# Hybrid diffusion backbone on one core: scan decays clamped on ScalarE, modulation in plain float32 on four column groups, the experts' first low parts moved to VectorE

**Trace summary.** One profiled execution on the slowest core, in us unless ns is written; L12 is line 12 of the kernel. 1 busy time (PEld: TensorE's weight loads), 2 busy tenths in 40 slices (PEclk: granted clock), 3 DMA queues, 4 the chain that ended last, 5 costly groups with the idle time before them and its releaser, 6 DMA issues. The chain is left out here.

```text
span 3141.8 us, 31642 instructions
## 1 busy us (share of the span) xinstructions
PE 2601.5 (83%) x12180; PEld 1989.4 (63%) x12180; DVE 1989.0 (63%) x2162; ACT 1552.8 (49%) x1757; POOL 804.5 (26%) x342
## 2 busy tenths in 40 slices
PE   6959878759997778569999998284997499999993
PEld 2338666547885446558888886273445388888882
DVE  6841587533224773768988775627664688887773
ACT  5631252221113552347777775323552177777772
POOL 0000055010001110235665553000000355655531
PEclk9969766879999889679999999596999599999996
DMA  8930021111224112449999994401001589999992
GB/s 306 368 113 22 23 91 51 54 54 67 88 54 77 16 11 94 178 164 382 370 368 381 372 372 187 181 28 40 1 1 64 188 323 356 367 379 370 359 351 99
DMA packets 167063, 578.74 MB, mean 184 GB/s; under 512 B 45044, under 2 KB 59996, under 8 KB 117756
## 3 DMA queue, kind: packets, MB, share of 16 engines
q1 hardware_dynamic: 147839, 555.65, 48.7%
q0 software_dynamic: 19072, 21.05, 2.0%
HBM read 579.13 MB, written 43.63 MB: 198 GB/s over the span
## 5 line engine op out<-in xcount | busy, mean ns | idle before, releaser
L1963 ACT ACTIVATE expert_parts<-expert_raw 128x2048 fp32r<-128x2048 f32 x374 | 714.3, 1921 | 150.3 <-PE ps L1797 150.0
L1856 DVE TENSOR_TENSOR expert_parts<-expert_raw,expert_parts 128x2048 fp32r<-128x2048 f32 x310 | 752.1, 2466 | 46.5 <-ACT expert_parts L1963 46.5
L1797 PE MATMUL ps<-expert_parts,expert_rows_T 128*128 128x512 f32 x3072 | 746.4, 398 | 4.7 <-DVE expert_rows_T L2015 4.7
L1797 PEld LDWEIGHTS ps<-expert_parts,expert_rows_T 128*128 128x128 f32 x3072 | 574.6, 189 | 140.4 <-DVE expert_rows_T L2015 5.5
L1797 PE MATMUL ps<-expert_parts,expert_hidden_T 128*128 128x512 f32 x1536 | 365.9, 394 | 7.5 <-issue 7.5
L1797 PEld LDWEIGHTS ps<-expert_parts,expert_hidden_T 128*128 128x128 f32 x1536 | 292.1, 190 | 70.9 <-issue 7.9
L1856 POOL TENSOR_TENSOR expert_parts<-expert_raw,expert_parts 128x2048 fp32r<-128x2048 f32 x64 | 304.8, 4762 | 22.4 <-ACT expert_parts L1963 20.6
L1819 POOL DMA_INDIRECT pairs<-expert_rows,misc x64 | 112.1, 1752 | 503.5 <-ACT expert_rows L1983 503.5
L1813 POOL DMA_INDIRECT expert_rows<-rows,misc x64 | 175.5, 2743 | 78.4 <-DVE misc L1698 36.7
L399 PE MATMUL ps<-const,work 128*128 128x128 f32 x224 | 53.5, 419 | 137.7 <-DVE work L373 92.5
L1797 PE MATMUL ps<-mod_parts,cond_parts 128*2 128x512 f32 x576 | 137.6, 402 | 17.9 <-DVE mod_parts L544 17.9
(11 more groups left out here) (342 smaller groups left out, 4581.5 us busy)
## 6 DMA issues: line engine op xcount, KB each, us to landing
expert_raw<-in_moe_w_gate_dram SPq DMA_DIRECT2D x128, 1024.0 KB, 6.9
expert_raw<-in_moe_w_up_dram SPq DMA_DIRECT2D x128, 1024.0 KB, 7.4
expert_raw<-in_moe_w_down_dram SPq DMA_DIRECT2D x128, 1024.0 KB, 8.1
mod_raw<-in_w_mod_dram SPq DMA_DIRECT2D x48, 1024.0 KB, 6.5
naqkv_raw<-in_ab_w_in_dram SPq DMA_DIRECT2D x24, 512.0 KB, 3.7
work<-pairs SPq DMA_DIRECT2D x20, 512.0 KB, 9.2
work<-cums SPq DMA_DIRECT2D x24, 384.0 KB, 4.4
work<-mods SPq DMA_DIRECT2D x12, 512.0 KB, 8.3
```

What stands on the lines that cost most here:

```text
L1797: mm = pe.matmul(out, stat[a], move[b], start=(first and i == 0), stop=(last and i == 2))
L1856: return eng.tensor_tensor(r["low"][i % SPLIT], r["raw"][i % RAW], r["high"][i % SPLIT].bitcast(F32), ALU.subtract)
L1963: act.activation(r["high"][i % SPLIT], r["raw"][i % RAW], ACT.Copy).then_inc(hi_ok, 1)
```

**Timings so far.**

| | us |
|---|---|
| median of 3 runs (lowest, highest) | 3143.61 (3143.24, 3146.08) |
| the profiled execution, its own time | 3143.55 |
| its span, first to last instruction | 3141.8 |
| modulation stage, with its set-up | 5.1 to 168.8 |
| norm of layer 0 | 168.8 to 210 |
| scan, diagonal part | 409.5 to 517 |
| router of layer 0, of layer 1 | 1314 to 1362, 2455 to 2501 |
| experts of layer 0, of layer 1 | 1363 to 1924, 2501 to 3094 |

**Reference program.**

```python
# modulation: from SiLU(c) and SiLU(c_ctx), two vectors of 1024, per layer 6 rows of 1024
mod = silu(cond) @ w_mod[layer] + b_mod[layer]      # w_mod (2, 1024, 6144): 12 x 4 MB

# layer 0, chunked scan (chunks of 128 tokens, 16 heads, 2 directions)
a_cum = cumsum(dt * a)
decay = exp(where(tri, a_cum[l] - a_cum[s], -inf))  # 128 x 128 per head, chunk, direction
cb = einsum('cln,csn->cls', C, B)                   # per group of 8 heads
y_diag = einsum('cls,csp->clp', cb * decay, x * dt)

# MoE, both layers: 32 experts, sigmoid router, one group of 4, the best 2 of it
hid = silu(x @ w_gate[e]) * (x @ w_up[e]); y = hid @ w_down[e]    # 6 MB of weights each
```

**Patch.**

1. **Modulation.** The weights are used as they come, in plain float32, with no high and low parts: 48 pieces are now 128 rows by 2048 columns (8 KB per partition), in 9 slots. Per piece PE does four matmuls of 512 columns whose results go to partitions 0, 32, 64 and 96 of four PSUM banks, so each uses another 32 columns of the array. The bias comes in 8 transfers of 2 KB runs. Results are stored in groups of four transfers as they are ready. x and ctx, and the gain and shift rows of the first norm, are loaded between the pieces, and squares, roots and gains of that norm are computed here (`prepared=True` leaves them out of `norm_stage`).
2. **Scan.** POOL's mask goes. ACT computes Relu(u - cum), which is never negative, in six 128x128 instructions, waits for its own results, and takes one Exp of the negative over 128x768; where the mask stood, the decay is now at most 1, and C.B is masked instead: DVE makes four masked copies (2 groups by 2 directions, multiplied by a triangle of ones) in place of two plain ones. One small copy of the sums (`u0`) is added to the conv stage.
3. **Router and experts.** POOL's five low parts and SP's five loads leave the router stage. DVE makes the five low parts in the experts stage, three ahead of the split of the first rows and two behind; SP loads pieces 7 to 11 there, each behind a low part.

```diff
 def modulation_stage(k):
+    CH, J, I = 512, 4, 2 * MOD // 2048
+    pieces = [(i, kk) for i in range(I) for kk in range(KD)]
...
+            for c, (i, kk) in enumerate(pieces):
+                pe.wait_ge(w_in[c % R], 16 * (c // R + 1))
...
+                for j in range(J):
+                    pe.matmul(k.ps[32 * j:32 * j + 2, i % 2 * J + j, :], c_cols[:, kk:16:8],
+                              slots[c % R][:, j * CH:(j + 1) * CH], start=(kk == 0), stop=(kk == KD - 1)).then_inc(used, 1)
...
 def ssd_diagonal_stage(k, v):
-                pool.tensor_tensor(tile, tile, mask, ALU.add).then_inc(masked, 1)
...
-                act.wait_ge(masked, u + 1)
+                act.wait_ge(v["cum_in"][u % NB], 16 * (u // NB + 1))
                 for t in range(NT):
                     part = decay[u % NB][:, t * P:(t + 1) * P]
-                    e = act.activation(part, part, ACT.Exp, bias=v["nac"][:, t, 16 * d + h:16 * d + h + 1])
-                e.then_inc(decayed, 1)
+                    act.activation(part, part, ACT.Relu, bias=v["u0"][:, t, 16 * d + h:16 * d + h + 1], scale=-1.0)\
+                        .then_inc(held, 1)
+                act.wait_ge(held, NT * (u + 1))
+                act.activation(decay[u % NB], decay[u % NB], ACT.Exp, scale=-1.0).then_inc(decayed, 1)
...
 def router_stage(k, layer, T, r):
-            for i in range(RAW, RAW + SPLIT):
-                sp.wait_ge(lo_g, i - RAW + 1)
-                load_piece(k, layer, r, sp, i, seq[i])
...
-            for i in range(SPLIT):
-                pool.wait_ge(hi_ok, i + 1)
-                pool.tensor_tensor(r["low"][i], r["raw"][i], r["high"][i].bitcast(F32), ALU.subtract).then_inc(lo_g, 1)
...
 def experts_stage(k, layer, T, r):
-            for i in range(RAW + SPLIT, len(seq)):
+            for i in range(RAW, len(seq)):
                 wait_low(sp, i - RAW)
                 load_piece(k, layer, r, sp, i, seq[i])
...
+            low("wg", 0, 0)
+            low("wg", 0, 1)
+            low("wu", 0, 0)
             low_rows_T(0)
+            low("wu", 0, 1)
+            low("wg", 1, 0)
             low_rows_T(1)
```

More of the change, by code:

```diff
@@ L168, in _ @@
             dve.wait_ge(const_in, 16)
-def modulation_stage(k, load_stream):
-    nc, io = k.nc, k.io
[L174 to L204, removed]
@@ L209, in _, with load, store @@
         def _(sp):
+            def load(c):
+                i, kk = pieces[c]
+                layer, col = divmod(i * 2048, MOD)
+                sp.dma_start(slots[c % R], io["w_mod"][layer][kk * P:(kk + 1) * P, col:col + 2048])\
+                    .then_inc(w_in[c % R], 16)
+            def store(i):
+                sp.wait_ge(taken, J * (i + 1))
+                for j in range(J):
+                    at = (i * J + j) * CH
+                    sp.dma_start(k.mods[:, at:at + CH], rows[j][:, i * CH:(i + 1) * CH]).then_inc(stored[i], 16)
             sp.dma_start(c_rows[0:8, :], io["c"].rearrange("a (k p) -> (a k) p", p=P)).then_inc(cond_in, 16)
             sp.dma_start(c_rows[8:16, :], io["c_ctx"].rearrange("(k p) -> k p", p=P)).then_inc(cond_in, 16)
-            product.early(sp)
+            for c in range(4):
+                load(c)
+            bias = io["b_mod"].rearrange("a l -> (a l)").rearrange("(i j n) -> j i n", j=J, n=CH)
+            for j in range(J):
+                for cond in range(2):
+                    sp.dma_start(rows[j][cond:cond + 1, :].rearrange("a (i n) -> a i n", n=CH), bias[j:j + 1])\
+                        .then_inc(bias_in, 16)
+            for c in range(4, len(pieces)):
+                if c >= R:
+                    sp.wait_ge(used, J * (c - R + 1))
+                load(c)
+                if c == KD + R:
+                    store(0)
+                    sp.dma_start(k.h[:, 0:LT, :], io["x"][0].rearrange("(t p) d -> p t d", p=P)).then_inc(stream_in, 16)
+                    sp.dma_start(k.h[:, LT:NT, :], io["ctx"][0].rearrange("(t p) d -> p t d", p=P)).then_inc(stream_in, 16)
+                if c == 2 * KD + R:
+                    store(1)
+                    sp.wait_ge(stored[0], 16 * J)
+                    sp.dma_start(g, io["norm1_g"][0:1, :].to_broadcast([P, D])).then_inc(gains_in, 16)
+                    for cond in range(2):
+                        sp.dma_start(gains[:, cond, :], k.mod_row(cond, 0, 1)).then_inc(gains_in, 16)
+                        sp.dma_start(shifts[:, cond, :], k.mod_row(cond, 0, 0)).then_inc(gains_in, 16)
+                if c == 3 * KD + R:
+                    store(2)
+            for i in range(3, I):
+                store(i)
+            for i in range(1, I):
+                sp.wait_ge(stored[i], 16 * J)
         @block.tensor
@@ L288, in _ @@
         def _(sp):
-            if not rows:
+            if not rows and not prepared:
                 sp.dma_start(g, g_row.to_broadcast([P, D])).then_inc(g_in, 16)
-            if mod and not rows:
+            if mod and not rows and not prepared:
                 for cond in range(2):
@@ L1838, in on_pool @@
     def on_pool(i):
[L1839 removed]
+        return seq[i][0] == "wd" and seq[i][2] == 1
     def wait_low(eng, i):
```

126 lines of the change are left out of this document (75 added, 51 removed).

**Predicted.** No one engine bounds the whole, PE being busy 83% of the span. Modulation -18.7, scan -12, router -42.6 and experts +2 sum to -71.3, from 3143.55 to 3072 us, range 3060 to 3100.

**Effect.** The kernel now needs 2.4% less time.

The changed kernel took **3067.43 us** (median of 4 runs, 3064.91 to 3070.24) against 3144.56 for the kernel before in the same series: a ratio of 0.9755, interval 0.9738 to 0.9772. The forecast was 3072 in a range of 3060 to 3100. The profiled execution took 3065.62 us, its span 3063.8, 78.0 less than before. The sum behind the forecast was 71.3, so the total is 7 us off, but the terms are off by up to 12, and partly against each other.

The account below looks back on a forecast made before the run.

Parts of the forecast that it names:

- DVE stands still beside POOL: Scan and router: DVE is stretched whenever POOL works beside it, as 0.95 us to 2.57 in the scan.
- Router, -42.6: Router stages: without POOL's five low parts DVE's chain ends 21.1 us earlier in layer 0, 21.5 in layer 1.
- Modulation, -18.7: Modulation and first norm: bound by DMA at 383 GB/s, norm's first operation at 163.4 instead of 182.18; bounds -4 to -23.
- PE's cost per piece, 2.0 us at clock 1.00: Modulation: four 512-column matmuls cost PE 2.0 us a piece, under the DMA's 2.74; bounds 1.0 and 3.83.
- halves (3.98 by my own sum): Modulation: column groups overlapping only in pairs, at half clock, cost PE 3.98 us a piece; total 3119.
- Scan, -12: Scan: ACT sets the pace at 2.75 us a unit, PE 0.4 behind a head; end at 504.7 against 517.06.
- Experts, +2: Experts stages: three low parts, 6.9 us, ahead of the rows' split cost +1 a layer; 0 to +8 for both.
- PE as the modulation's bound: Modulation rival: quarters might not overlap, 3.83 us a piece, total 3112, or in pairs at half clock, 3119; chance 0.08.
- Slower than before: Modulation rival: PE at half clock and quarters without overlap, 7.66 us a piece, +223, about 3296; chance 0.03.
- The scan's rival: Scan: handoffs on ACT make a unit 3.2 us, so the scan gains nothing, total 3084; chance 0.07.
- the late pieces: Experts rival: loads 7 to 11 come late in both stages, 14 us a layer, total 3100; chance 0.04.
- That the long DVE operations weren't POOL's: Router rival: long DVE operations due to ACT or DMA, so 42.6 doesn't come, total 3115; chance 0.02.

Follow-up runs that it names:

- the kernel above: Changed kernel with each 1 MB modulation piece landing in four runs of 2 KB per partition, eight slots in place of nine: 3079.14 us, ratio 0.9781.
- kernel with one group: Changed kernel with all four matmuls of a modulation piece on columns 0 and 1, results on partitions 0 and 1: 3101.44 us, ratio 0.9857.
- rows first: Changed kernel with one low part instead of three ahead of the first split of rows on DVE in both experts stages: 3060.66 us, ratio 0.9725.
- two low parts early: Changed kernel with the first two of DVE's low parts moved to the end of its list in the router stage: 3063.76 us, ratio 0.9731.

**Why the prediction was right, and where its steps were not.**

The total was missed by only 7 us because larger misses stood against each other: -12.4 in the modulation, -4.3 in the scan, +3.0 in the routers, +3.8 in the experts and +3.1 in the stages that were to stay as they were. That closeness is in part luck; the mechanisms are not.

**DVE stands still beside POOL: right.** This was the reading on which 55 of the 71 us rested, and both experiments that put POOL's work back, with nobody waiting for it, brought back 21.2 and 19.5 us in the routers and 16.0 in the scan. One word of it was too strong: DVE is not stretched "whenever POOL works beside it", but when its operation begins while one of POOL's is under way. In the router POOL's five follow each other without a gap, so every DVE operation met one; in the scan of the kernel before it was 10 of the 32 long operations.

**Router, -42.6: the mechanism right, layer 1 mis-sized.** Layer 0 came out at -21.2 for a forecast of -21.1. In layer 1 I called the stretch 2458.82 to 2481.58 five stretched operations because layer 0 had five. It held four of 4.4 us, one of 1.64 and a wait of 3.2 us for the bias row, which stays: -18.4 where the step said -21.5. Two of its rows, in the kernel before:

```profile
2462.11 1.64 DVE L1640 TENSOR_TENSOR work<-work 128x128 f32<-128x128 f32 x1 [3.20 <-issue]
2463.78 4.41 DVE L1642 TENSOR_TENSOR work<-work 128x32 f32<-128x32 f32 x1
```

Two rows at the ends of a stretch don't say what lies in it.

**Modulation, -18.7: the mechanism right, two terms mis-sized, -31.1 measured** (-30.5 of it up to the norm's first operation). The stage is bound by transfers, as forecast, without the hole. The kernel before was not at two limits that coincide, as the first reading had it: PE alone held it to 358 GB/s, and transfers with 2 KB runs moved 395 in the kernel above. The rate of 383 GB/s was taken from the experts' stretch, 372 at a share of 0.97. But in that row PE is busy 400.00 of 400 us: it is a rate that PE set, not one that the queues can reach. They reach 420. The last piece was there at 144.6 instead of 154.7, 10 us. The tail from there to the norm's first operation was 7.1 us (144.58 to 151.71) instead of 8.7. The upper bound of 394 GB/s, "383 plus 3%", was made from the same wrong row, which is why even -23 didn't hold the -31.

**PE's cost per piece, 2.0 us at clock 1.00: wrong twice, without effect.** It is 1.04 at the full clock and 1.89 at the half one, and the kernel did run at the half one for a good part of the stage: after PE had waited 8.64 us for a piece while x and ctx were loaded, the stretches from 62 to 76 us show a granted clock of 0.50, and 0.67 is the mean from 25 to 150. I held against the rivals that the clock was 1.00 even in the hole of the earlier trace rows; this was no evidence. In the first microseconds the stretches print 1.00 (the changed kernel's own row from 17 to 25 us does, while its pieces there last 1.89 us). The weight loads of the kernel with one group, in order of time, lie 0.80 to 0.85 us apart up to 15.76 and half as far from then on:

```profile
14.11 0.13 PEld L260 LDWEIGHTS ps<-work,misc 128*2 128x2 f32 x1 [0.72 <-issue]
14.96 0.13 PEld L260 LDWEIGHTS ps<-work,misc 128*2 128x2 f32 x1 [0.72 <-issue]
15.76 0.09 PEld L260 LDWEIGHTS ps<-work,misc 128*2 128x2 f32 x1 [0.67 <-issue]
16.18 0.09 PEld L260 LDWEIGHTS ps<-work,misc 128*2 128x2 f32 x1 [0.34 <-issue]
```

The Trainium skill, "TensorE: Matmul & The Clock Gate", section "What's actually happening", has an idle PE at the lower clock; the trace agrees, with 0.50 granted from 62 us on, while PE waited. With four groups beside each other even the half clock fits under 2.48 us, with halves (3.98 by my own sum) it would not have: the forecast was saved by a factor that it had not counted on. The kernel with 2 KB runs prints a clock of 1.00 for the whole stretch, and yet its pieces last 1.89 us; that contradiction stays open, and nothing in the time hangs on it.

**Scan, -12: the mechanism right, the ACT unit sized too long, -16.3 measured.** ACT sets the end, and PE is closer behind than the step had it, 0.14 us a head and not 0.4. A unit takes 2.63 us where the sum had 2.75: the Exp starts 0.03 us behind the last Relu, and the next unit's first Relu 0.09 us before the Exp has ended in the records (459.99 against 460.08). 32 times 0.12 is 3.8 of the 4.3 us. With PE this near, a shorter ACT unit would bring an earlier first head and hardly more: some 0.4 us between the heads, three times 0.14, an estimate from these rows.

**Experts, +2: the cause right, the starting point that it was counted from wrong, +5.8 measured.** The step took the stage to begin 1.1 us after the second gather was issued, at 1362.6, so that 6.9 us of low parts would end at 1369.5, just behind the rows. The row of the gather's end isn't the stage's beginning: PE's first instruction in it is at 1366.15, marked as waiting for L137, the next row shown in the same group. From there the low parts end 3.7 us behind the rows. The bound of +3.9 a layer did hold it. The loads of pieces 7 to 11, moved behind these low parts, cost nothing that shows: with rows first both stages are back at or under their old length with the loads where the change put them.

**The rivals.** PE as the modulation's bound did not come about, and the one-group kernel priced it: +31.7 us in the stage, where I had +40. Slower than before needed no overlap and the half clock together; the half clock came, the overlap saved it. The scan's rival (an ACT unit of 3.2 us) and the late pieces did not come about. That the long DVE operations weren't POOL's is refuted.

**What to carry to other kernels.**

Read a rate from a stretch only if nothing else in that row is full: a DMA share near 1.00 and a busy PE can stand together, and then the row says what the busier one allows. If an operation on DVE takes many times its usual length, look for the POOL operation beside it before blaming data or waits; here the two parts that silenced POOL brought 56 us in the router and scan stages, out of 77 in all, and gave back 6 in the experts stages, where the work had gone. And when work is moved to the head of a stage, count from the stage's first instruction, and put it behind whatever the next engine needs first: that alone gave 7 us more in the two experts stages.

**What the runs showed that I had not expected.**

Four plain float32 matmuls on four column groups take 1.04 us at the full granted clock and 1.89 at the half, against 3.43 us on one group. Transfers of 1 MB ran at 420 GB/s with 8 KB runs per partition and at 395 when they wrote 2 KB runs.

The stall works in the other direction too. The second row gather of a stage, issued by POOL, took 0.99 us in the changed kernel and 2.20 with two low parts early, where DVE is on a low part beside it. The kernel before shows it all through its experts stages (minimum, median and maximum of its 64 gathers):

```profile
L1813 POOL DMA_INDIRECT expert_rows<-rows,misc x64: 988/2909/3111, 1360.0 to 3017.8; - x64
```

The 56 gathers that began while DVE was on a low part took 2.88 to 3.11 us, the six that began beside no DVE operation 0.99 to 1.00. PE is busy 400.00 of 400 us there, so these slower gathers cost the steady part nothing.
